# Seven gate outputs of a three-layer stack with 512-column matmuls, and fewer fillers ahead of the first transposes

**Profiler page.** One profiled execution on the slowest core, in us unless ns is written; L12 is line 12 of the kernel. 1 busy time (PEld: TensorE's weight loads), 2 busy tenths in 40 slices (PEclk: granted clock), 3 DMA queues, 4 the chain that ended last, 5 costly groups with the idle time before them and its releaser, 6 DMA issues.

```text
span 865.9 us, 13072 instructions
## 1 busy us (share of the span) xinstructions
PE 855.6 (99%) x5402; PEld 761.1 (88%) x5402; DVE 630.1 (73%) x880; ACT 426.9 (49%) x613; POOL 79.7 (9%) x81
## 2 busy tenths in 40 slices
PE   9999999999999999999999999999999999999996
PEld 7998999999888987878888888889988888889885
DVE  5999956688586675797777764687987877777445
ACT  5646454456664874435444453256553644445320
POOL 0350100121103001011000000021100200000000
PEclk9999999999999999999999999999999999999999
DMA  8963776664355752647566555487544756655531
GB/s 275 271 180 99 193 209 184 172 186 131 98 170 173 243 170 97 171 159 240 184 194 186 184 191 194 122 262 212 177 132 134 246 180 190 194 182 186 192 122 50
DMA packets 121973, 154.46 MB, mean 178 GB/s; under 512 B 11647, under 2 KB 98074, under 8 KB 121914
## 3 DMA queue, kind: packets, MB, share of 16 engines
q1 hardware_dynamic: 120042, 148.36, 56.6%
q0 software_dynamic: 1872, 5.26, 1.9%
HBM read 151.48 MB, written 1.05 MB: 176 GB/s over the span
## 4 chain that ended last, share of the span: by engine, by line
PE 97%; DVE 2%; ACT 0%; issue 0%; POOL 0%; DVEq 0%; POOLq 0%
PE acc L596 20%; PE acc L597 20%; PE acc L598 19%; PE acc L634 16%; PE acc L638 8%; PE acc L719 1%; PE acc L716 1%; PE acc L717 1%; PE misc L807 1%; PE misc L797 1%; PE acc L667 1%; DVE y L2167 1%; PE misc L856 1%; PE misc L1081 0%; PE misc L1058 0%; DVE x L2184 0%
## 5 line engine op out<-in xcount | busy, mean ns | idle before, releaser
L1704 DVE TENSOR_TENSOR w_lo<-staged,w_hi 128x1024 fp32r<-128x1024 f32 (+1 forms) x274 | 331.4, 1231 | 133.9 <-ACT w_hi L1271 133.1
L1271 ACT CAST w_hi<-staged 128x1024 fp32r<-128x1024 f32 (+1 forms) x274 | 277.8, 1044 | 87.6 <-DMA staged<-in_ffn_w_down 44.5
L596 PE MATMUL acc<-x_parts,w_hi 128*128 128x256 f32 (+2 forms) x712 | 203.6, 286 | 0.0
L597 PE MATMUL acc<-x_parts,w_hi 128*128 128x256 f32 (+2 forms) x712 | 201.0, 282 | 0.0
L598 PE MATMUL acc<-x_parts,w_lo 128*128 128x256 f32 (+2 forms) x712 | 199.9, 281 | 0.0
L634 PE MATMUL acc<-x_parts,w_hi 128*128 128x512 f32 x576 | 198.0, 396 | 0.0
L638 PE MATMUL acc<-x_parts,w_lo 128*128 128x256 f32 x576 | 149.6, 280 | 0.0
L596 PEld LDWEIGHTS acc<-x_parts,w_hi 128*128 128x128 f32 x712 | 133.7, 188 | 1.6 <-issue 1.0
L598 PEld LDWEIGHTS acc<-x_parts,w_lo 128*128 128x128 f32 x712 | 134.6, 189 | 0.0
L597 PEld LDWEIGHTS acc<-x_parts,w_hi 128*128 128x128 f32 x712 | 133.9, 188 | 0.7 <-issue 0.2
L634 PEld LDWEIGHTS acc<-x_parts,w_hi 128*128 128x128 f32 x576 | 103.4, 188 | 19.9
(11 more groups left out here) (394 smaller groups left out, 1262.5 us busy)
## 6 DMA issues: line engine op xcount, KB each, us to landing
staged<-in_ffn_w_gu SPq DMA_DIRECT2D x88, 512.0 KB, 3.6
staged<-in_w_in SPq DMA_DIRECT2D x58, 512.0 KB, 3.8
staged<-in_ffn_w_down SPq DMA_DIRECT2D x44, 512.0 KB, 3.4
staged<-in_gla_w_in SPq DMA_DIRECT2D x24, 512.0 KB, 4.4
staged<-in_moba_w_in SPq DMA_DIRECT2D x24, 512.0 KB, 4.0
staged<-in_w_o SPq DMA_DIRECT2D x8, 512.0 KB, 3.8
staged<-in_gla_w_out SPq DMA_DIRECT2D x8, 512.0 KB, 3.8
staged<-in_moba_w_out SPq DMA_DIRECT2D x8, 512.0 KB, 3.8
```

The costliest lines, as they stand in the source:

```text
L596: pe.matmul(dst, st_hi, mv_hi, start=start, stop=False)
L597: pe.matmul(dst, st_hi, mv_lo, start=False, stop=False)
L1271: nc.scalar.copy(hi, raw).then_inc(rounded, 1)
L1704: nc.vector.tensor_tensor(lo, raw, hi, ALU.subtract).then_inc(split, 1)
```

**Timings so far.**

| what | value |
|---|---|
| median time | 867.57 us |
| profiled execution, time | 867.62 us |
| its span | 865.9 us |
| TensorE matmul busy | 855.6 us (99%) |
| VectorE busy | 630.1 us (73%) |
| ScalarE busy | 426.9 us (49%) |
| chain that ended last | TensorE 97%, VectorE 2% |
| granted TensorE clock | 0.998 of full |
| VectorE sum of two halves in the feed-forward (reduction, 128x1024 to 128x512) | mean 1217 ns |
| ScalarE rounding of a slot, VectorE rest of a slot | mean 1044 ns, 1231 ns |

**Reference program.**

```python
h = rms_norm(concat([meta, x]), pre_norm_g)
z = h @ w_in                                   # 1024 x 7328
(pv, pg, cq, ckv, kr, mg, cu, cg, sbcx, sg, gl) = split_cols(z)
y_a = (pool_mixer(pv, ...) * silu(pg)) @ w_out_pool
y_b = (mla_attention(cq, ckv, kr, ...) * silu(mg)) @ w_out_mla
y_c = (conformer_conv(cu, ...) * silu(cg)) @ w_out_conf
y_d = (short_conv(sbcx, ...) * silu(sg)) @ w_out_sc
gts = sigmoid(gl + gate_bias).reshape(b, l, 4, 1024)
m = gts[:,:,0]*y_a + gts[:,:,1]*y_b + gts[:,:,2]*y_c + gts[:,:,3]*y_d
h_res = h_res + rms_norm(m @ w_o, post_norm_g)
```

**Patch.** Of the twelve gate outputs of sc, pool and conf, seven (sc 0, 1, 2, pool 0, 2, conf 0, 2) are built by `wide_stage`; VectorE sums their halves into `gates` and frees the accumulator, and ScalarE then applies the sigmoid in place. VectorE waits for that before it multiplies y by such a gate. The filler matmuls in the prologue go from 14 to 10 and from 5 to 3. `wide_slot` and `wide_stage` get an offset c0 for the columns of x.

```diff
+SUMMED = [("sc", 0), ("sc", 1), ("sc", 2), ("pool", 0), ("pool", 2), ("conf", 0), ("conf", 2)]
...
-            for _ in range(14):
+            for _ in range(10):
                 pe.matmul(open_bank("vec_g")[:, 0:2 * P], w_gk[:, 0:P], w_gk[:, 0:2 * P], start=True, stop=True)
...
-            keep_awake(open_bank("x0_0"), 5)
+            keep_awake(open_bank("x0_0"), 3)
             pe.wait_ge(s["rstd0"], 1)
             keep_awake(open_bank("x0_0"), 1)
...
-            t_stage(FIRST["gate_sc"], 8, OUT["gate_sc0"], xm_hi, xm_lo)
+            wide_stage(FIRST["gate_sc"], 6, OUT["gate_sc0"], META)
+            t_stage(FIRST["gate_sc"] + 6, 2, OUT["gate_sc3"], xm_hi, xm_lo)
...
-                t_stage(FIRST["gate_pool%d" % h], 4, OUT["gate_pool%d" % (2 * h)], xm_hi, xm_lo)
+                wide_stage(FIRST["gate_pool%d" % h], 2, OUT["gate_pool%d" % (2 * h)], META)
+                t_stage(FIRST["gate_pool%d" % h] + 2, 2, OUT["gate_pool%d" % (2 * h + 1)], xm_hi, xm_lo)
...
-                t_stage(FIRST["gate_conf%d" % h], 4, OUT["gate_conf%d" % (2 * h)], xm_hi, xm_lo)
+                wide_stage(FIRST["gate_conf%d" % h], 2, OUT["gate_conf%d" % (2 * h)], META)
+                t_stage(FIRST["gate_conf%d" % h] + 2, 2, OUT["gate_conf%d" % (2 * h + 1)], xm_hi, xm_lo)
...
                 name = "gate_%s%d" % (b, i)
+                if (b, i) in SUMMED:
+                    await_out(act, name)
+                    for c in (2 * i, 2 * i + 1):
+                        last = nc.scalar.activation(gates[:, c, :], gates[:, c, :], ACT.Sigmoid, bias=gate_bias(b, c))
+                    last.then_inc(s["gated"], 1)
+                    return
...
+            def sum_gate(b, i, stage, index):
+
+                name = "gate_%s%d" % (b, i)
+                slot_done(dve, stage, index)
+                parts = acc[:, pair(name), :, :].rearrange("p b (s n) -> p b n s", s=2)
+                taken(nc.vector.tensor_reduce(halves(gates, i), parts, AX.X, ALU.add), name)
+
             def gate_out(b, i):
 
                 name = "y_%s%d" % (b, i)
+                if (b, i) in SUMMED:
+                    dve.wait_ge(s["gated"], SUMMED.index((b, i)) + 1)
...
             for sl in slots(FIRST["gate_sc"], 8):
                 lead(sl)
+                if sl.index in (1, 3, 5):
+                    sum_gate("sc", sl.index // 2, "gate_sc", sl.index)
...
                     for sl in slots(FIRST[stage], 4):
                         lead(sl)
+                        if sl.index == 1:
+                            sum_gate(b, 2 * h, stage, 1)
```

More of the change, by code:

```diff
@@ L398, in hybrid_stack @@
             "cleared", "conf_rounded", "conf_sig", "conf_split", "conf_squared", "conf_u", "conf_zn", "const_loaded",
-            "conv_done", "cum_ready", "e_ready", "end_ready", "exp_done", "gain_loaded", "gain_scaled", "gg0_ready",
+            "conv_done", "cum_ready", "e_ready", "end_ready", "exp_done", "gain_loaded", "gated", "gain_scaled", "gg0_ready",
             "gg1_ready", "gk_loaded", "glu_ready", "h_gated", "h_rounded", "hidden_ready", "h_split", "heads_done", "intra_ready",
@@ L621, in t_stage, with wide_slot @@
                            first=sl.index % 2 == 0, last=sl.index % 2 == 1)
-            def wide_slot(sl, p, half):
+            def wide_slot(sl, p, half, c0=0):
                 ready(sl)
@@ L634, in with_both @@
                             return pe.matmul(acc[:, p, b, :].rearrange("p (s n) -> p s n", s=2), hi[:, c, cols],
-                                             x_parts[:, :, k, 0:ROWS], start=k == 0, stop=k == KC - 1)
+                                             x_parts[:, :, k, c0:c0 + ROWS], start=k == 0, stop=k == KC - 1)
                         def with_high():
-                            return pe.matmul(acc[:, p, b, 0:ROWS], lo[:, c, cols], x_hi[:, k, 0:ROWS], start=False, stop=False)
+                            return pe.matmul(acc[:, p, b, 0:ROWS], lo[:, c, cols], x_hi[:, k, c0:c0 + ROWS], start=False, stop=False)
                         if k == 0:
@@ L646, in wide_slot, with wide_stage @@
                 mm.then_inc(weights_used, 1)
-            def wide_stage(first, count, out0):
+            def wide_stage(first, count, out0, c0=0):
                 for sl in slots(first, count):
@@ L653, in wide_stage @@
                         open_out(OUTS[o])
-                    wide_slot(sl, o % 2, sl.index % 2)
+                    wide_slot(sl, o % 2, sl.index % 2, c0)
             def first_slots(turn):
```

**After the run.** The edit hardly moved the run time (+0.33%).

The changed kernel takes 870.31 us (869.48 to 870.49, 8 runs) against 867.54 us (866.99 to 868.06, 8 runs) for the kernel before: a ratio of 1.0033, 95% interval 1.0024 to 1.0042. It is slower by 2.8 us. The profiled execution took 869.48 us, the fastest of the eight, with a span of 867.7 us (865.9 before).

What follows compares the result with a forecast made beforehand. The prediction took TensorE to bound the kernel everywhere. From 867.6 us it took 0.6 (matmuls) and 1.4 (prologue) and added 1.8 (sum of conf0) and 1.0 (sum of conf2): 868.4 us, between 866.0 and 870.3.

Steps and rivals of the forecast that it cites:

- TensorE bounds the kernel: Whole kernel: TensorE is busy 855.6 of 865.9 us and holds 97% of the chain of waits.
- The wide matmuls save 0.6 us: Seven gate outputs: three 256-column matmuls become one of 512 and one of 256, saving 0.08 us per output.
- The prologue saves 1.4 us: Start of the kernel: with fewer fillers the turning of x on TensorE starts before 13.03 us, saving 1.4 us.
- the vector's copy at 12.00 us: Prologue: the next limit once fillers are fewer; ScalarE awaits this VectorE copy before it rounds the first chunk.
- In the sc and pool gates VectorE has gaps to hold the sums: Sc and pool gates: VectorE's new sums, 1.2 us each, fit into its gaps; no term in the total.
- The sum of conf0 makes a wait of 1.2 us: First conf half: VectorE has no gap before taking y_pool2, so TensorE waits at gate_conf2; 1.2 to 2 us.
- The sum of conf2 delays the conformer's operand by about 1 us: Conf gates: VectorE's sum of conf2 delays conf's split operand, adding about 1 us.
- The case named as the strongest way to a slower end: Both conf waits in full (2.0 and 1.5 us), prologue gain eaten by a later transfer or ScalarE: about 870.5 us.

**Why the prediction was wrong.**

The main cause of the outcome: in the new form ScalarE waited for VectorE's sum before it rounded the next weight slots, and VectorE's next split waited for that rounding, so gates and y were taken out late, the conformer's operand was ready late, and TensorE lost 4.5 us ahead of four outputs. With ScalarE's rounding moved ahead of that wait, and nothing else changed, the kernel took 866.23 instead of 870.31 us, and 1.2 us of the 4.5 was left, VectorE's own time for one sum.

The forecast was 868.4 us, no change that counts, with 0.3 for slower; 870.31 us was measured. Point by point:

- *TensorE bounds the kernel, so what delays it moves the end.* Right. Its distance to the kernel before at the first matmul of y_conf0 (+1.65 us) was nearly that at the end of the span (+1.8).
- *The wide matmuls save 0.6 us.* Right within 0.1 us: a wide output took 5.63 us against 5.70, and with the two conf gates wide but their sums left out the kernel took 866.08 us, against 866.51 with them narrow.
- *The prologue saves 1.4 us.* Too low. With the fewer fillers alone the kernel took 865.58 against 867.47 us, -1.9. The estimate took the vector's copy at 12.00 us as a fixed limit. But it hangs on the landing of the second half of x, whose square VectorE began at 7.37 us in the trace before and at 6.58 us in the one after. With the old number of fillers and only the gates changed it began at 6.41 us, and the transposes still began at 13.20 us; with fewer fillers this landing is what counts, and it is not the same in every execution.
- *In the sc and pool gates VectorE has gaps to hold the sums.* This step failed; it put these sums at nothing. The gaps were there (2.57 us ahead of a split), but they were waits for ScalarE's rounding, and the sum delays that rounding. One turn of sum, sigmoid, rounding and split took 6.24 us, against 5.63 us of TensorE per output, and the first turn 7.53 us, as the 1.28 us load of ScalarE's table fell into it. So the last sc sum came late, and TensorE lost 1.1 us at the second output of y_sc and the gate behind it. With sc 2 and both conf gates as before, no wait for an accumulator was left.
- *The sum of conf0 makes a wait of 1.2 us, up to 2 where ScalarE delays the next split; taken as 1.8.* Right in mechanism; it measured 2.0 us, 1.2 of it VectorE's own time, which stayed when ScalarE rounded first.
- *The sum of conf2 delays the conformer's operand by about 1 us.* Too low, and by the wrong way: it measured 1.4 us, and it went to nothing when ScalarE rounded first, so here the whole of it was order and not VectorE's time.

In the sum: -0.6 - 1.4 + 2.8 = +0.8 us was forecast. Measured were -1.9 us for the prologue alone and +4.5 us for the gates alone (871.99 us). The case named as the strongest way to a slower end, 870.5 us by full conf waits and a lost prologue, gave nearly the right time by luck, from another sum: the prologue's gain was not lost, and the gates cost more than the two conf waits.

Open is the last part. The traced execution of the changed kernel took 869.48 us, and TensorE's starts explain its span; the other seven took 870.04 to 870.49 us, and no trace shows in which stage. The prologue gave 2.4 us in the traced one and 1.9 us by the times of the run with the fewer fillers alone; that this is part of it is argued and not shown.

**What to carry to other kernels.**

Work moved to an engine with gaps is free only if nothing waits for what it delays: ask what ended each gap, and follow the new wait through every queue that is worked in order until it either meets slack or comes back to the same engine. If it comes back, the turn of that loop, here 6.24 us against 5.63, has to stay below the bottleneck's own period. And before a wait for another engine's result goes into a queue, put ahead of it the work that others need and that does not depend on it; here that one line was worth 4 us.

**What the runs showed of the hardware.**

Short waits of TensorE were followed by a lower clock in two of the traced executions. In the profiled execution of the kernel with the fewer fillers alone, the second half of x landed later (VectorE began on it at 7.60 us), TensorE ran out of fillers and waited 0.64 us and 0.21 us. The windows view of TensorE in that execution (length, busy time, matmul count, granted clock, DMA share, GB/s):

```profile
10.00:13.00 3.00, 2.15 (x12) 1.00 1.03 346
13.00:20.00 7.00, 7.00 (x30) 0.51 1.11 312
20.00:22.00 2.00, 2.00 (x17) 1.00 1.10 358
```

The granted clock fell from 1.00 to about 0.5, the 1.2 GHz level, and stayed there for 7 us, although TensorE was busy again. From the first matmul of z (13.05 us) to its first run of sixteen (20.48 us) it took 7.4 us, against 4.7 us (12.04 to 16.70) in the trace of the changed kernel. This one of ten executions took 869.43 us, against 865.13 to 866.29 us for the others, so what is left of the fillers has little margin.

The same came in the middle of the kernel. With the gates alone changed, TensorE waited 1.87 us ahead of gate_conf2 (it starts at 180.51 us), and the windows view of that execution shows:

```profile
175.00:179.00 4.00, 3.64 (x31) 1.00 0.72 213
179.00:181.00 2.00, 0.49 (x2) 0.95 0.61 133
181.00:183.00 2.00, 2.00 (x8) 0.50 0.41 142
183.00:185.00 2.00, 2.00 (x10) 0.70 0.00 0
185.00:187.00 2.00, 2.00 (x13) 1.00 0.32 54
```

Gate_conf2 took 187.76 - 180.51 = 7.25 us there, against 183.73 - 178.02 = 5.71 us in the trace of the changed kernel, where a wait of 1.86 us at the same place left the clock at 1.00. Of two waits of one length, one was followed by a gate 1.5 us longer and the other was not. Little of it reached the end of the kernel: from the start of gate_conf2 to that of y_conf0 it took 193.56 - 180.51 = 13.05 us with the lower clock and 190.83 - 178.02 = 12.81 us without, because without it TensorE had to wait 1.23 us for the conformer's operand and with it not at all. By the Trainium skill, "TensorE: Matmul & The Clock Gate", section "What's actually happening", a clock gate lets through half of the array's clock unless TensorE has been busy of late. The traces agree on the two levels, 0.50 and 1.00; at which of them a wait of this length ended differed between the two executions.
